# Two buffers in a pool mixer, woven operation chains and a turned permutation in an S5 setup

## The diff under test

Pool mixer: two input buffers that alternate by tile, a work buffer more, and `pool_part` of a tile emitted behind the next tile's matmuls. S5 tables: the three chains are recorded and emitted in turns, each with a scratch of its own; the table A starts from two squarings of its own instead of the end of the first chain. S5 blocks: the products of block pb+1 are emitted between the matmul groups of block pb, their results alternate between two places, and the barrier behind each block is gone. Normalization: the permuting access pattern moves from the output to the input.

```diff
-  dst: h_bf[:, k, :].rearrange("p (j c) -> p c j", j=8)[:, 64 * n:64 * n + 64, :]
+  dst: h_bf[:, k, :].rearrange("p (j c) -> p c j", j=8)[:, :, 64 * n:64 * n + 64]
...
-  activation(out=dst(k, n), in_=UA(6144 + i * 512, [[8, 64], [1, 8]]), func=AF.Identity,
+  activation(out=dst(k, n), in_=UA(6144 + i * 512, [[1, 8], [8, 64]]), func=AF.Identity,
...
+            bufA = [abuf[0], abuf[1]]
+            bufW = [abuf[2], Ureg[:, 15408:17472]]
...
-                    if mt < 4:
-                        pool_part(mt)
+                    if 1 <= mt <= 4:
+                        pool_part(mt - 1)
...
+            rec[0] = ch1
...
             for j in range(1, 8):
-                cmul(tab(PCo, j, 0), tab(PCo, j, 1), tab(PCo, j - 1, 0), tab(PCo, j - 1, 1), sm["Lr"], sm["Li"], sm["t1"], [("PC", j - 1), "Lr", "Li"], ("PC", j))
+                cmul(tab(PCo, j, 0), tab(PCo, j, 1), tab(PCo, j - 1, 0), tab(PCo, j - 1, 1), sm["Lr"], sm["Li"], sm["s1"], [("PC", j - 1), "Lr", "Li"], ("PC", j), tk="cm1")
+            rec[0] = ch2
...
+            rec[0] = ch3
+            cmul(sm["L2r"], sm["L2i"], sm["Lr"], sm["Li"], sm["Lr"], sm["Li"], sm["s3"], ["Lr", "Li"], "L2", tk="cm3")
+            cmul(sm["L4r"], sm["L4i"], sm["L2r"], sm["L2i"], sm["L2r"], sm["L2i"], sm["s3"], ["L2"], "L4", tk="cm3")
+            cmul(tab(Ao, 0, 0), tab(Ao, 0, 1), sm["L4r"], sm["L4i"], sm["L4r"], sm["L4i"], sm["s3"], ["L4"], ("A", 0), tk="cm3")
...
+            rec[0] = None
+            merge_emit([ch1, ch2, ch3])
...
+            ALT = (4352, 5376, 6400, 0)
+
+            def arr_of(i, pb):
+                if i < 4 and pb % 2 == 1:
+                    return UA(ALT[i], [[128, 8], [16, 8], [1, 16]])
+                return HA(i * 1024, [[128, 8], [16, 8], [1, 16]])
...
-                P.barrier()
...
+            emit_list(gen_cmul(0))
+            for pb in range(4):
+                mod_feed(7)
+                nxt = gen_cmul(pb + 1) if pb + 1 < 4 else []
+                groups = gen_groups(pb)
+                per = (len(nxt) + len(groups) - 1) // len(groups)
+                ni = 0
+                for gl in groups:
+                    emit_list(nxt[ni:ni + per])
+                    ni += per
+                    emit_list(gl)
+                emit_list(nxt[ni:])
+            P.barrier()
```

More of the change, by code:

```diff
@@ L359, in pre_norm @@
                     if perm:
-                        P.op("act", lambda e, k=k, n=n, i=i: e.activation(out=dst(k, n), in_=UA(6144 + i * 512, [[8, 64], [1, 8]]), func=AF.Identity,
+                        P.op("act", lambda e, k=k, n=n, i=i: e.activation(out=dst(k, n), in_=UA(6144 + i * 512, [[1, 8], [8, 64]]), func=AF.Identity,
                                                                           bias=modv2[:, ms, k:k + 1], scale=gsv2[:, ms, k:k + 1]),
@@ L479, in mixer0 @@
             pool_tail = [None]
+            bufA = [abuf[0], abuf[1]]
+            bufW = [abuf[2], Ureg[:, 15408:17472]]
+            P.op("dve", lambda e: e.memset(bufW[1][:, 0:16], 0.0), writes=[("abufW", 1)])
             def pool_part(g):
                 w = (2, 4, 8, 16)[g]
-                cur = 0
+                a_ = bufA[g % 2]
+                ka = ("abuf", g % 2)
+                cur, kc = a_, ka
+                step_i = 0
                 for sh in (1, 2, 4, 8):
@@ L486, in pool_part @@
                         break
-                    nxt = 1 if cur != 1 else 2
+                    nxt, kn = bufW[step_i % 2], ("abufW", step_i % 2) if step_i % 2 == 1 else ("abuf", 2)
                     P.op("dve", lambda e, cur=cur, nxt=nxt, sh=sh: e.tensor_tensor(
[L489 to L498, removed]
+                        out=nxt[:, 16:16 + S], in0=cur[:, 16:16 + S], in1=cur[:, 16 - sh:16 - sh + S], op=ALU.add),
+                        reads=[kc], writes=[kn])
+                    cur, kc = nxt, kn
+                    step_i += 1
+                P.op("dve", lambda e, cur=cur, w=w, a_=a_: e.scalar_tensor_tensor(
+                    out=dbf, in0=cur[:, 16:16 + S], scalar=1.0 / w, in1=a_[:, 16:16 + S], op0=ALU.mult, op1=ALU.subtract),
+                    reads=[kc, ka], writes=["dbf"])
+                P.op("dve", lambda e, cur=cur, w=w: e.tensor_tensor(out=tmp[3][:, 0:w - 1], in0=cur[:, 16:16 + w - 1], in1=invfix[:, 0:w - 1], op=ALU.mult),
+                     reads=[kc, "invfix"], writes=["t3"])
+                P.op("dve", lambda e, w=w, a_=a_: e.tensor_tensor(out=dbf[:, 0:w - 1], in0=tmp[3][:, 0:w - 1], in1=a_[:, 16:16 + w - 1], op=ALU.subtract),
+                     reads=["t3", ka, "dbf"], writes=["dbf"])
                 for n in range(4):
@@ L518, in mixer0 @@
                         if mt < 4:
-                            P.op("act", lambda e, psb=psb, n=n: e.activation(out=abuf[0][:, 16 + n * 512:16 + (n + 1) * 512], in_=PS[psb][:], func=AF.Copy),
-                                 reads=["ps%d" % psb], writes=[("abuf", 0)])
+                            P.op("act", lambda e, psb=psb, n=n, mt=mt: e.activation(out=bufA[mt % 2][:, 16 + n * 512:16 + (n + 1) * 512], in_=PS[psb][:], func=AF.Copy),
+                                 reads=["ps%d" % psb], writes=[("abuf", mt % 2)])
                         else:
@@ L662, in mixer1 @@
             sm = {}
-            names = ["lamre", "lamim", "dt", "ar", "ai", "mag", "kq", "yy", "s2", "c2", "sn", "cs", "nr", "den", "qr", "qi", "t0", "t1", "Lr", "Li", "ir", "ii"]
+            names = ["lamre", "lamim", "dt", "ar", "ai", "mag", "kq", "yy", "s2", "c2", "sn", "cs", "nr", "den", "qr", "qi", "t0", "t1", "Lr", "Li", "ir", "ii", "L2r", "L2i", "L4r", "L4i", "s1", "s2", "s3"]
             for i, nm in enumerate(names):
@@ L676, in mixer1, with merge_emit, cmul @@
                 P.op("sp", lambda e, dst_=dst_, src_=src_: e.dma_start(out=dst_, in_=src_), writes=[key], chan="s5s")
+            rec = [None]
             def V(fn, reads, writes, eng="dve"):
-                P.op(eng, fn, reads=reads, writes=writes)
+                if rec[0] is not None:
+                    rec[0].append((eng, fn, list(reads), list(writes)))
+                else:
+                    P.op(eng, fn, reads=reads, writes=writes)
+            def merge_emit(chains):
+                idx = [0] * len(chains)
+                while any(idx[c] < len(chains[c]) for c in range(len(chains))):
+                    for c in range(len(chains)):
+                        if idx[c] < len(chains[c]):
+                            eng_, fn_, r_, w_ = chains[c][idx[c]]
+                            idx[c] += 1
+                            P.op(eng_, fn_, reads=r_, writes=w_)
             def tt(out, a, b, op, reads, writes):
                 V(lambda e: e.tensor_tensor(out=out, in0=a, in1=b, op=op), reads, writes)
-            def cmul(orr, oi, ar_, ai_, br_, bi_, t_, keys_in, key_out):
+            def cmul(orr, oi, ar_, ai_, br_, bi_, t_, keys_in, key_out, tk="cm_t"):
                 keys_in = list(keys_in)
-                tt(t_, ai_, bi_, ALU.mult, keys_in, ["cm_t"])
+                tt(t_, ai_, bi_, ALU.mult, keys_in, [tk])
                 tt(orr, ar_, br_, ALU.mult, keys_in, [key_out])
-                tt(orr, orr, t_, ALU.subtract, [key_out, "cm_t"], [key_out])
-                tt(t_, ai_, br_, ALU.mult, keys_in, ["cm_t"])
+                tt(orr, orr, t_, ALU.subtract, [key_out, tk], [key_out])
+                tt(t_, ai_, br_, ALU.mult, keys_in, [tk])
                 tt(oi, ar_, bi_, ALU.mult, keys_in, [key_out])
-                tt(oi, oi, t_, ALU.add, [key_out, "cm_t"], [key_out])
+                tt(oi, oi, t_, ALU.add, [key_out, tk], [key_out])
             V(lambda e: e.activation(out=sm["dt"], in_=sm["dt"], func=AF.Exp), ["dt"], ["dt"], "act")
@@ L726, in mixer1 @@
             PCo, PBo, PPo, Ao = 6144, 6656, 7168, 7680
+            ch1, ch2, ch3 = [], [], []
+            rec[0] = ch1
             V(lambda e: e.tensor_copy(out=tab(PCo, 0, 0), in_=sm["Lr"]), ["Lr"], [("PC", 0)])
@@ L746, in mixer1 @@
             for j in range(5, -1, -1):
-                cmul(tab(PPo, j, 0), tab(PPo, j, 1), tab(PPo, j + 1, 0), tab(PPo, j + 1, 1), sm["ir"], sm["ii"], sm["t1"], [("PP", j + 1), "ir", "ii"], ("PP", j))
-            for im in range(2):
-                V(lambda e, im=im: e.tensor_copy(out=tab(Ao, 0, im), in_=tab(PCo, 7, im)), [("PC", 7)], [("A", 0)])
-            for lev in range(1, 8):
-                cmul(tab(Ao, lev, 0), tab(Ao, lev, 1), tab(Ao, lev - 1, 0), tab(Ao, lev - 1, 1), tab(Ao, lev - 1, 0), tab(Ao, lev - 1, 1), sm["t1"], [("A", lev - 1)], ("A", lev))
+                cmul(tab(PPo, j, 0), tab(PPo, j, 1), tab(PPo, j + 1, 0), tab(PPo, j + 1, 1), sm["ir"], sm["ii"], sm["s2"], [("PP", j + 1), "ir", "ii"], ("PP", j), tk="cm2")
+            rec[0] = ch3
+            cmul(sm["L2r"], sm["L2i"], sm["Lr"], sm["Li"], sm["Lr"], sm["Li"], sm["s3"], ["Lr", "Li"], "L2", tk="cm3")
+            cmul(sm["L4r"], sm["L4i"], sm["L2r"], sm["L2i"], sm["L2r"], sm["L2i"], sm["s3"], ["L2"], "L4", tk="cm3")
```

(62 more changed lines are left out.)

## What the kernel has to compute

```python
def pool_mixer(a, w_group, ch_scale):          # windows 2, 4, 8, 16, one for each group of 128 channels
    cs = jnp.cumsum(a.astype(F32), axis=1)
    ...
        mean = (c_g - lagged) / jnp.minimum(pos, float(w))
        diffs.append(mean - a[..., sl].astype(F32))
    d = jnp.stack(diffs, axis=2).astype(a.dtype)
    y = jnp.einsum('bsgi,gio->bsgo', d, w_group)
    return y.reshape(a.shape) * ch_scale

def s5_mixer(u, lam_re, lam_im, b_re, b_im, c_re, c_im, d_skip, log_dt, w_glu):
    lam = lax.complex(lam_re.astype(F32), lam_im.astype(F32))
    dt = jnp.exp(log_dt.astype(F32))[:, None]
    lam_bar = jnp.exp(lam * dt)
    b_bar = ((lam_bar - 1.0) / lam)[..., None] * bmat
    ...
    _, states = lax.associative_scan(combine, (a_seq, bu), axis=1)
    y = jnp.einsum('gnp,bsgp->bsgn', cmat, states).real.reshape(b, s_len, SSM_WIDTH)
    y = y + d_skip.astype(F32) * uf
    g = jax.nn.gelu(y).astype(u.dtype)
    a, b = jnp.split(g @ w_glu, 2, axis=-1)
    return a * jax.nn.sigmoid(b)
```

## Baseline

| | us |
|---|---|
| median of 2 runs | 3900.47 (3873.45 and 3927.49) |
| profiled execution: time, span of its slowest core | 3875.37, 3873.8 |
| TensorE matmuls busy, VectorE, ScalarE | 2530.2 (65%), 1479.9 (38%), 926.3 (24%) |
| mean granted TensorE clock, cores 0 to 7 | 0.802 to 0.803 |
| pool mixer: first tile's eviction to the end of its eight tiles | 720.71 to 825.99 |
| S5 scalars and tables: start of the powers, first 128x1024 product | 2315.54, 2349.39 |
| S5 blocks: first product of each, start of the copies behind the last | 2349.39, 2404.63, 2445.91, 2497.30, 2538.72 |
| permuted normalization: first scaled tile, first matmul behind it | 2572.69, 2646.74 |
| a normalization without permutation: end of its reciprocals, first matmul behind it | 1178.09, 1209.79 |
| small table operations: spacing of a dependent one, of an independent one | 0.29, 0.11 |
| matmuls of one tile of the pool mixer, 32 in a row | 6.9 to 8.9 |

### Profiler output for the unedited kernel

One profiled execution on the slowest core, in us unless ns is written; L12 is line 12 of the kernel. 1 busy time (PEld: TensorE's weight loads), 2 busy tenths in 40 slices (PEclk: granted clock), 3 DMA queues, 4 the chain that ended last, 5 costly groups with the idle time before them and its releaser, 6 DMA issues.

```text
span 3873.8 us, 37039 instructions; the slowest of 8 cores (3859.6 to 3873.8 us)
## 1 busy us (share of the span) xinstructions
PE 2530.2 (65%) x12187; PEld 1157.5 (30%) x12400; DVE 1479.9 (38%) x2597; ACT 926.3 (24%) x1421; POOL 167.1 (4%) x320
## 2 busy tenths in 40 slices
PE   1699987352655999876999832435213365699984
PEld 0244432121312444323444312422000121244431
DVE  0411144537374111353221456740786045322143
ACT  2311113434133111133111100175212123311110
POOL 0000000000000000000000000000000000000000
PEclk9799997686677999978999965557555686799997
DMA  8133333021511222321223324301022400122333
GB/s 171 22 60 55 63 57 50 12 38 33 98 33 17 39 38 43 59 47 22 39 39 51 57 47 71 60 0 51 21 37 36 97 1 0 18 38 39 51 57 109
DMA packets 70730, 181.77 MB, mean 47 GB/s; under 512 B 8464, under 2 KB 25488, under 8 KB 68496
## 3 DMA queue, kind: packets, MB, share of 16 engines
q0 software_dynamic: 45504, 143.84, 22.7%
q1 hardware_dynamic: 25040, 35.55, 3.1%
HBM read 306.41 MB, written 16.78 MB: 83 GB/s over the span
## 4 chain that ended last, share of the span: by engine, by line
PE 58%; DVE 18%; ACT 8%; DMA 8%; issue 7%; SPq 0%; DVEq 0%; ACTq 0%; another core or an unknown queue 0%; POOLq 0%; POOL 0%
PE ps L411 31%; PE ps L431 14%; DVE ttmp L379 4%; ACT Hreg L364 3%; DVE xT_sb L383 3%; PE ps L951 3%; DVE rstd L377 2%; DVE Hreg L682 2%; DMA Ureg<-Ud_scr 2%; DMA Yd_scr<-Ureg 2%; DVE Ureg L682 2%; PE ps L641 2%; PE ps L813 1%; PE ps L515 1%; ACT Ureg L333 1%
## 5 line engine op out<-in xcount | busy, mean ns | idle before, releaser
L411 PE MATMUL ps<-Hreg,ring 128*128 128x512 bf16 x5517 | 1220.2, 381 | 167.2 <-ACT Hreg L364 161.1
L411 PEld LDWEIGHTS ps<-Hreg,ring 128*128 128x128 bf16 x5632 | 552.1, 98 | 831.0 <-issue 174.9
L431 PE MATMUL ps<-Ureg,ring 128*128 128x512 bf16 x2760 | 623.0, 383 | 11.8 <-DMA ring<-wout_r 5.8
L417 DVE TENSOR_TENSOR Ureg<-ps,Ureg 128x512 bf16<-128x512 f32 x352 | 243.5, 692 | 994.7 <-PE ps L411 987.5
L415 ACT ACTIVATE Ureg<-ps 128x512 bf16<-128x512 f32 x352 | 210.1, 597 | 994.9 <-PE ps L411 994.9
L431 PEld LDWEIGHTS ps<-Ureg,ring 128*128 128x128 bf16 x2816 | 277.5, 99 | 348.1 <-issue 22.8
L392 DVE TENSOR_TENSOR sqt<-ps,Hreg 128x512 bf16<-128x512 f32 x160 | 103.9, 687 | 578.0 <-PE ps L394 494.9
L390 ACT ACTIVATE Hreg<-ps 128x512 f32<-128x512 f32 x160 | 95.0, 597 | 752.0 <-PE ps L431 551.3
L270 PE MATMUL ps<-condb,ring 128*128 128x1 bf16 x1152 | 38.5, 165 | 213.3 <-DVE Hreg L682 88.3
L864 DVE SCALAR_TENSOR_TENSOR Hreg<-Hreg,Ureg 128x64 f32<-128x64 f32 (+3 forms) x512 | 131.1, 336 | 120.2 <-ACT Hreg L847 120.2
L336 PE MATMUL ps<-Ureg,ones 128*128 128x512 bf16 x186 | 103.0, 567 | 108.7 <-ACT Ureg L333 95.2
(11 more groups left out here) (138 smaller groups left out, 1958.7 us busy)
## 6 DMA issues: line engine op xcount, KB each, us to landing
ring<-win_r POOLq DMA_DIRECT2D x88, 512.0 KB, 5.1
ring<-wout_r POOLq DMA_DIRECT2D x128, 352.0 KB, 4.3
ring<-ada_r POOLq DMA_DIRECT2D x72, 512.0 KB, 7.4
xT_sb<-xT SPq DMA_DIRECT2D x8, 1024.0 KB, 22.2
outT<-xT_sb SPq DMA_DIRECT2D x8, 1024.0 KB, 11.4
ring<-about_r POOLq DMA_DIRECT2D x8, 512.0 KB, 6.3
Ud_scr<-Ureg SPq DMA_DIRECT2D x8, 512.0 KB, 2.7
Ureg<-Ud_scr SPq DMA_DIRECT2D x32, 128.0 KB, 2.9
```

What stands on the lines that cost most here:

```text
L411: P.op("pe", lambda e, slot=slot, k=k, which=which, psb=psb, ns=ns: e.matmul(PS[psb][:], ring[:, slot, k * 256 + which * 128:k * 256 + whi ...
L417: P.op("dve", lambda e, m=m, ns=ns, pb=pb: e.tensor_tensor(out=u_bf[:, m, ns], in0=PS[pb][:], in1=u_bf[:, m, ns], op=ALU.mult), reads=["ps ...
L431: P.op("pe", lambda e, slot=slot, kk=kk, m=m, ns=ns, psb=base + nn: e.matmul(PS[psb][:], ring[:, slot, kk * 128:(kk + 1) * 128], u_bf[:, m ...
```

## Timing with the edit

The kernel now needs 2.3% less time.

The changed kernel took 3785.17 us in the median against 3875.18 us of the kernel before, run beside it: ratio 0.9768, 95% interval 0.9757 to 0.9779, 2.3% faster. The profiled execution's slowest core has a span of 3781.8 us, 92.0 less than before.

What follows compares the result with a forecast made beforehand. TensorE mostly stands still in the changed stretches, so savings there should reach the end almost whole: 35 + 10 + 32 + 2 = 79 us from the profiled 3874, thus 3795 us, 8 times in 10 between 3755 and 3845.

Steps and rivals of the forecast that it cites:

- Pool mixer: Pool mixer: VectorE's running sums, 40 us of TensorE waits, run under a tile's matmuls; about 5 us left, 35 saved.
- Permuted normalization: Permuted normalization on ScalarE: scattering the input instead of the output takes 32 tiles from about 74 to 42 us, 32 saved.
- Tables: S5 tables: weaving three chains of dependent 128x32 operations takes 33 us to about 22; 10 saved, with more operations.
- S5 blocks: S5 blocks: 18 multiplies a block hidden under matmul groups, but ring-load waits return to the path; 187 us against 189, 2 saved.
- The other side: Permuted normalization: scattered read costs ScalarE as much as scattered write, 32 us stay, about 3830 us; within 2%, chance 0.45.

## Afterwards

### Why the prediction was right

The change made the kernel 2.3% faster (3785.17 us against 3875.18), because it took 92.9 us out of four stretches in which TensorE waited for VectorE, ScalarE or loads: VectorE's work was laid under other work (pool mixer, S5 blocks), its chains were made to fill each other's waits (tables), and ScalarE's permuting pass got cheaper. Undoing the parts one at a time cost 41.1 us (place of the pool work on TensorE's queue), 33.8 us (direction of the permutation), 15.7 us (woven table chains, with the squarings that the new chain adds) and 3.6 us (woven S5 products). The stretches of the two traces say the same: 41.3, 34.3, 12.8 and 4.5 us. 3795 us were forecast, 10 too many. The mechanism of the three large terms was the one that acted; the small one, for the S5 blocks, had its direction right and counted more work as hidden than was.

- **Pool mixer: 35 us forecast, 41.3 measured.** The step was that VectorE's running sums, for which TensorE waited 40.0 us in four waits, would run under the next tile's matmuls and leave 5 us. They left 3.5. With the pool work put back behind its own tile, and nothing else, the waits were 40.3 us and the kernel 41.1 us slower. The missing piece of the sum is the clock. TensorE's idle time in the stretch fell by 35.0 us (43.0 to 7.9), and its busy time by another 6.3 (62.3 to 56.0), while the granted clock of the stretch rose from 0.81 to 0.97 of full speed. Before, the engine came back from its waits at 1.2 GHz, the lower of its two levels (1.2 and 2.4): behind the wait of 8.45 us the granted clock was 0.50 from 747.96 to 754.00 and 0.99 from 754.00 to 759.30. So a tile's 32 matmuls took longer before (first two lines) than after (last two):

```profile
731.29 8.22 PE L515 MATMUL ps<-Hreg,ring 128*128 128x512 bf16 x32
...
750.43 8.88 PE L515 MATMUL ps<-Hreg,ring 128*128 128x512 bf16 x31
```

```profile
731.86 7.07 PE L523 MATMUL ps<-Hreg,ring 128*128 128x512 bf16 x32
...
741.14 7.07 PE L523 MATMUL ps<-Hreg,ring 128*128 128x512 bf16 x32
```

  One tile after, behind a wait of 1.60 us, took 8.27 us. A wait taken away is worth more than its length when the engine came back from it slow.
- **Permuted normalization: 32 us forecast, 34.3 measured.** The step was that only the output was scattered (2-byte elements 512 bytes apart, 2774 ns a tile of 512), and that reading 4-byte elements 32 bytes apart costs less; it was sized by a VectorE operation with that step in input and output, 1077 ns. The tile took 1299 ns, and the scale operations paced the stretch at about 1.2 us a tile instead of 2.3. With the pattern put back on the output the tile took 2772 ns and the kernel 33.8 us more. The same pass without any permutation takes 813 ns, so the read still costs 486 ns a tile. The Trainium skill, "SBUF — State Buffer", section "Door 1: The DMA port swizzle", says that SBUF has lines of 16 bytes and that an access that crosses to a new line pays. The trace agrees for this read, where every element lies on another line (1299 against 813 ns). What makes the scattered write so dear, its direction, its 2-byte elements or its 512-byte step, was not tried apart.
- **Tables: 10 us forecast, 12.8 measured.** The step was that a dependent 128x32 operation starts 0.29 us after its forerunner and an independent one 0.11 us, so that three woven chains fill each other's waits. 151 operations took 33.9 us before, 167 take 21.1 after. With the same 167 emitted one chain after the other they took 37.6 us, and the kernel 15.7 us more.
- **S5 blocks: 2 us forecast, 4.5 measured, and 3.6 when it was undone.** This is the largest rewrite of the change and it is worth least. The step was that the products (18 of 1222 ns a block) are hidden under the matmul groups, but that modulation matmuls, which stand on TensorE's queue ahead of each block's groups and wait for ring loads, come back on the path, so that little is left. In the changed kernel the chain of waits through the blocks shows exactly these loads (start us, us, what):

```profile
2357.58 11.89 DMA ring<-ada_r
...
2405.82 6.73 DMA ring<-ada_r
...
2413.79 6.98 DMA ring<-ada_r
...
2457.09 5.32 DMA ring<-ada_r
```

  and ScalarE's copies of the groups pause for 16.4, 18.4 and 8.8 us between blocks, where the usual pause is 0.74:

```profile
2372.22 0.28 ACT L843 ACTIVATE Ureg<-ps 128x128 bf16<-128x128 f32 x1 [16.38 <-PE ps L836]
...
2374.26 0.28 ACT L843 ACTIVATE Ureg<-ps 128x128 bf16<-128x128 f32 x1 [0.74 <-PE ps L836]
...
2386.26 0.28 ACT L843 ACTIVATE Ureg<-ps 128x128 bf16<-128x128 f32 x1 [2.84 <-PE ps L836]
2389.39 0.28 ACT L843 ACTIVATE Ureg<-ps 128x128 bf16<-128x128 f32 x1 [2.84 <-PE ps L836]
...
2423.51 0.28 ACT L843 ACTIVATE Ureg<-ps 128x128 bf16<-128x128 f32 x1 [18.39 <-PE ps L836]
...
2465.10 0.28 ACT L843 ACTIVATE Ureg<-ps 128x128 bf16<-128x128 f32 x1 [8.76 <-PE ps L836]
```

  The lines also show what the step had too large. A group with two products woven in comes every 3.1 us (2386.26 to 2389.39), one without every 1.02, because VectorE then sets the pace: it was busy 23.1 of the 24.6 us from 2371.43 to 2396.05. So most of the products were not hidden. An estimate from the two traces: without the waits between blocks (13.6 and 9.9 us before, 41.3 beyond the usual pauses after) the blocks take 165.8 us before and 143.6 after. Weaving, with the barriers dropped, saved about 22 us of the 70 that the products of three blocks take, and the longer waits took about 18 back. The steps of the sum behind the forecast's 187 us are not on record, so that it came near confirms no single one of them.

  With the chunks of blocks 1 to 3 spread among the groups, and nothing else, the ring waits fell from 44.5 to 14.4 us and the kernel by 27.8 us, to 3755.77: the feed at the head of a block was what took the time back. Spreading the feed without weaving was not run.

  One half-sentence of this step was too round: that VectorE had hid those waits before. In the kernel before, the chain held loads of 10.1 and 6.8 us ahead of blocks 1 and 3, because the operations that end a stage's modulation stand on VectorE's queue ahead of the products and wait for the modulation matmuls:

```profile
2488.98 6.83 DMA ring<-ada_r
...
2496.76 0.18 DVE L276 TENSOR_TENSOR modv<-ps,adab 128x24 f32<-128x24 f32 x1 [9.60 <-PE ps L270]
```

  By the estimate above, the blocks before would have taken 165.8 us with all loads hidden, and the new order with its 184.9 would have lost time.
- **The other side** (the scattered read as dear as the scattered write, about 3830 us) did not come: 1299 against 2774 ns.

The differences of the four terms, 6.3, 2.8, 2.3 and 2.5 us, all lie on the same side, and add up to the 13.9 us by which the sum of 79 was short of the stretches' 92.9. Against the median only 10 are left, because the forecast was counted from the span of the profile before (3874) and the device time lies a few us above the span (3781.8 after).

### What to carry to other kernels

When work is woven under another engine's work, ask two things: whether the engine that does the woven work then sets the pace, and what stands next on the other engine's queue. Here 70 us of products (three blocks of 23) were woven in; by the estimate above about 22 us were saved, because VectorE was then busy almost all the time, and 4 us came out, until the matmuls that wait for loads were spread too, which gave 28 us more. A second buffer is a permit, not a gain; the place on the queue of the engine that waits decides. If a permutation has to be made in a pass, measure it on either side of the pass: the same 512 elements took 2774 ns scattered on writing and 1299 ns on reading, and 813 ns in order.

### What the runs showed of the hardware that was not expected

A tile of ScalarE that writes bf16 to places 512 bytes apart takes 2772 to 2774 ns for 512 elements, 3.4 times its 813 ns in order. For the pass in order the Trainium skill, "ScalarE: Activation LUTs", section "What ACT_TABLE_LOAD costs", gives a fixed part of 186 ns, 0.833 ns an element and about 93 ns for each per-partition operand; with two of them an estimate from that page is 799 ns, and the trace agrees with 813.

VectorE starts independent 128x32 operations every 0.10 us although each is recorded as 0.18 us long. Two lines of the changed kernel's timeline show it, one operation and then four merged in 0.49 us:

```profile
2282.31 0.18 DVE L704 TENSOR_TENSOR Ureg<-Hreg,Ureg 128x32 f32<-128x32 f32 x1
2282.41 0.49 DVE L704 TENSOR_TENSOR Hreg<-Hreg,Ureg 128x32 f32<-128x32 f32 x4
```

So the records of such small operations overlap, and a busy time that counts the overlap once is no measure of their work: 151 operations were 23.5 us busy in the tables before, 167 are 18.6 us busy after. A better one is the number of starts: 167 at 0.10 us are about 17 us, an estimate from these lines, so that the 21.1 us of the woven tables leave little to gain by order alone.
